# The second layer's sample rows, projected for one head pair at a time in fp32 column tiles, with an own order of a step for each engine

## The chip, the cores and the metric

The kernel runs on one core of a Trainium2 chip. The metric is the device time of one execution in microseconds (us). A time for the kernel is the median of its runs.

## The reference

One inference step of a two-layer trunk. There are 512 prompt frames (four tiles of 128 rows) and 32 sample frames that continue a stream with 128 cached frames. Layer 1 is stick-breaking attention with 16 heads. Layer 2, which the change touches, is latent attention with 8 heads:

```python
latent = rms_norm(a[..., :KV_LORA], g_kv_a)                       # 544 rows x 512, and 128 cached rows
kv = (latent @ w_kv_b).reshape(bsz, t_len, MLA_HEADS, MLA_NOPE + MLA_V)
k_nope, v = rms_norm(kv[..., :MLA_NOPE], g_knope), kv[..., MLA_NOPE:]
qa = rms_norm(proj[..., :Q_LORA], g_qa)                            # 544 rows x 512
q = (qa @ w_q_b).reshape(bsz, t_len, MLA_HEADS, MLA_QK)            # 128 + 64 columns for a head
qn = rms_norm(q[..., :MLA_NOPE], g_qn)
qp = rope(rms_norm(q[..., MLA_NOPE:], g_qp), pos)
o = mla_attend(q, k_nope, kpe_all, v, t0)                          # softmax, chunk-causal mask
x = x + gated_out(o, gate, w_o)
```

Prompt rows attend to the prompt; the 32 sample rows attend to the 128 cached rows and to themselves.

## The kernel before, in words

All engines run lists that are written out by hand; semaphores hold them together. The second layer goes through its 8 heads in four pairs (`MP`). A step attends pair p and, between the pieces of that, projects pair p + 1 (`AHEAD` kinds of the list). Before step 0 stands the fill, p = -1, which only projects pair 0; the last step, p = 3, only attends and mixes in the output product. One list, `FILL_D`, `STEP_D` or `LAST_D`, is read by all engines for one kind of step (`order_d`), each engine taking its part of each entry.

Projection goes by chunks. A chunk is a query product ("Q", tile t) or a key-value product ("K", tile t) of 128 rows; `CD` is their number. Each is a sum over four k of three matmuls in split precision (`three`: high by high, high by low, low by high), 384 columns wide for Q, 512 for K. Before, there are 11: Q0 to Q4 and K0 to K5, where tile 4 (`NT`) has the 32 sample rows in 128 columns and tile 5 (`TT`) the cached rows. A chunk then passes through the engines: ScalarE squares it (and copies the values of K), VectorE sums and averages ("Q" and "K" in its list), GpSimd raises to the power -1/2 (`rms_d`), VectorE scales ("N" with the chunk's number; for Q also the rotary part), TensorE turns it with transposes into the bank `XB` ("X" for Q, "Y" for K, "P" for a K turn of the pair that is about to be attended), ScalarE empties that bank (`xev_d`), which the next turn waits for. Products alternate between two PSUM banks, four in the fill (`chunk_bank`, `chunk_free`).

Attention has nine units for a pair: unit 0 the sample rows of both heads, then for each head four query tiles with 512, 384, 256 and 128 keys. "S" is the score product on TensorE, the maximum on VectorE and the exponential on ScalarE; "R" is VectorE's scaling; "T" is the turn of the probabilities and its evacuation; "O" the product with the values and VectorE's gating.

Weights of a pair (`WD` = 896 columns by four k) are loaded on SP's queue into the one tile `raw` by eight DMAs (`load_heads`), and split by ScalarE (`whi`) and VectorE (`wlo`) in four pieces, "W" in the list, two steps ahead. Before, a piece of `raw` is free for the next load as soon as it is split. The form of small fp32 products in column tiles is already in the kernel, for the sample rows of the first layer (`sample_k`) and of the final product (`last_sample`), where four groups of 32 output partitions take the 32 rows against four column blocks of unsplit weights.

Of the kernel before, what the change touches and what calls it, by code (L numbers as in the profile page):

```python
# [64 lines left out]
for _g in range(G_D, G_OB):  # L65
# [48 lines left out]
TURN = {"Q": "X", "K": "Y"}  # L114
STEP_D = [("Q", 0), ("P", 5), ("N", 0), ("K", 0), ("S", 0), ("N", 1), ("R", 0), ("Q", 1), ("X", 0), ("S", 1),
# [6 lines left out]

FILL_D = []
for _j, _chunk in enumerate(CHUNKS):
    FILL_D.append(_chunk)
    if _j:
        FILL_D.append(("N", _j - 1))
    if _j in (2, 4, 6, 8):
        FILL_D.append(("W", (_j - 2) // 2))
    if _j > 2:  # L130
        FILL_D.append((TURN[CHUNKS[_j - 3][0]], CHUNKS[_j - 3][1]))
FILL_D += [("N", CD - 1)] + [(TURN[CHUNKS[_j][0]], CHUNKS[_j][1]) for _j in (CD - 3, CD - 2)]


LAST_D = [("P", TT),
# [17 lines left out]
AHEAD = {"C", "M", "G", "X", "Z", "Q", "K", "Y", "N"}  # L153


def order_d(p):

    return FILL_D if p < 0 else STEP_D if p + 1 < MP else LAST_D

# [13 lines left out]
def build(nc, a, out, scratch):  # L173
# [19 lines left out]
    with ExitStack() as ctx:  # L193
# [23 lines left out]
        chunk_mask = keep("chunk_mask", [P, P], BF16)  # L217
        g_qk = keep("g_qk", [P, 2, 2, HD])
        g_q = keep("g_q", [P, QK])
# [14 lines left out]
        sq_pe = keep("sq_pe", [P, ROPE])  # L234
        pe_tmp = keep("pe_tmp", [P, 3, ROPE])
        ssq = keep("ssq", [P, 2, 4])
# [225 lines left out]
        def chunk_bank(q, par, c):  # L462

            return (PRJ + TRB)[c % 4] if q == 0 else PRJ[(par + c) % 2]
# [798 lines left out]
        def _(act):  # L1263
# [279 lines left out]
            for n in range(2 * NH):  # L1543
# [4 lines left out]
                if n == 1:  # L1548
                    qa_hi(TT - 1)
# [818 lines left out]
```

## Time and profile before

| what | before |
|---|---|
| median of 3 runs | 775.38 us (775.18 to 775.95) |
| the profiled execution | 774.07 us, span 772.3 us |
| TensorE busy | 737.0 us, 95% of the span |
| VectorE, ScalarE, GpSimd busy | 56%, 42%, 15% |
| TensorE's share of the chain that ended last | 87% |
| granted clock, mean | 0.997 |

The span is the time from the first to the last instruction of the profiled execution; the execution's time also holds what lies around it. Busy shares are of the span. The chain that ended last is followed back from the last instruction, at each step to what released it. Times of rows are in us from the start of the span; a matmul's start comes before the end of the one ahead of it, as matmuls are pipelined.

### The profile page before, as it was taken

The numbers are of one execution on the slowest core, as the hardware profiler recorded it, in microseconds if no ns is written. First come the engines' busy times: TensorE is split into PE (matmuls) and PEld (weight loads), VectorE is DVE, ScalarE is ACT, GpSimd is POOL, SyncE is SP. The second block draws the span as 40 slices with busy tenths as digits, with TensorE's granted clock in tenths as the row PEclk, the third lists the DMA queues.
The fourth block names the chain that finished last, engine by engine and source line by source line (L and its number), as shares of the span: only waits on it lengthen the run. The fifth ranks groups of instructions, "written<-read, shape, count | busy, mean of one in ns | idle before, by whom it ended". The sixth has DMA issues, their size and how long they took to land.

```text
span 772.3 us, 13646 instructions
## 1 busy us (share of the span) xinstructions
PE 737.0 (95%) x4769; PEld 609.8 (79%) x4769; DVE 433.8 (56%) x1068; ACT 323.5 (42%) x824; POOL 117.2 (15%) x184
## 2 busy tenths in 40 slices
PE   5999999999999999999997999999999999999996
PEld 4888888888888887688896799987766777665685
DVE  5637575767675757642346434176665665655433
ACT  7354445454445444415625433243443442444421
POOL 3212011111111111000112101332111111120011
PEclk9999999999999999999999999999999999999998
DMA  8441323222222223070342313311010020013303
GB/s 243 123 140 39 107 58 90 64 82 63 81 63 82 75 72 107 33 224 28 143 147 92 118 55 96 97 48 48 25 48 24 15 70 27 0 42 108 111 1 115
DMA packets 69721, 61.95 MB, mean 80 GB/s; under 512 B 7560, under 2 KB 56224, under 8 KB 69664
## 3 DMA queue, kind: packets, MB, share of 16 engines
q1 hardware_dynamic: 69664, 61.20, 25.3%
q8 instruction: 34, 0.56, 0.3%
q14 instruction: 23, 0.19, 0.1%
HBM read 51.02 MB, written 10.17 MB: 79 GB/s over the span
## 4 chain that ended last, share of the span: by engine, by line
PE 87%; DVE 6%; ACT 3%; issue 2%; POOL 1%; DMA 1%; SPq 0%; DVEq 0%; POOLq 0%; ACTq 0%
PE bank L492 17%; PE bank L494 16%; PE bank L493 16%; PE bank L793 3%; PE bank L827 3%; PE bank L803 3%; PE bank L837 2%; PE bank L1107 2%; PE bank L1135 2%; PE bank L839 2%; PE bank L838 2%; PE bank L1152 2%; PE bank L1154 2%; PE bank L1153 2%; PE bank L1105 2%; PE bank L705 2%
## 5 line engine op out<-in xcount | busy, mean ns | idle before, releaser
L492 PE MATMUL bank<-whi,hthi 128*128 128x384 f32 (+3 forms) x376 | 130.1, 346 | 4.2 <-DVE wlo L1898 3.5
L494 PE MATMUL bank<-whi,htlo 128*128 128x384 f32 (+3 forms) x376 | 125.5, 334 | 0.0
L493 PE MATMUL bank<-wlo,hthi 128*128 128x384 f32 (+3 forms) x376 | 125.4, 334 | 0.0
L492 PEld LDWEIGHTS bank<-whi,hthi 128*128 128x128 f32 x376 | 70.7, 188 | 10.2 <-issue 7.6
L492 PE MATMUL bank<-hthi,whi 128*128 128x272 f32 x256 | 75.2, 294 | 0.0
L494 PE MATMUL bank<-hthi,wlo 128*128 128x272 f32 x256 | 73.5, 287 | 0.0
L493 PE MATMUL bank<-htlo,whi 128*128 128x272 f32 x256 | 73.5, 287 | 0.0
L494 PEld LDWEIGHTS bank<-whi,htlo 128*128 128x128 f32 x376 | 70.6, 188 | 1.7
L493 PEld LDWEIGHTS bank<-wlo,hthi 128*128 128x128 f32 x376 | 70.8, 188 | 1.5
L1270 ACT ACTIVATE whi<-raw,g_col 128x512 fp32r<-128x512 f32 (+2 forms) x104 | 65.3, 687 | 15.6 <-PE bank L839 15.6
L1898 DVE SCALAR_TENSOR_TENSOR wlo<-raw,g_col,whi 128x512 fp32r<-128x512 f32 (+2 forms) x104 | 68.5, 708 | 5.0 <-ACT whi L1270 5.0
L1747 POOL TENSOR_TENSOR rstd<-msq,neg_half 128x4 f32<-128x4 f32 x32 | 36.1, 1129 | 220.1 <-DVE msq L1948 220.1
L1821 POOL TENSOR_TENSOR rstd<-msq,neg_half 128x2 f32<-128x2 f32 (+1 forms) x44 | 36.9, 838 | 153.2 <-DVE msq L2194 153.2
L2003 DVE TENSOR_TENSOR_SCAN left<-stay,seen 128x512 f32<-128x512 f32 (+3 forms) x64 | 52.4, 818 | 2.2 <-ACT stay L1383 2.1
L492 PEld LDWEIGHTS bank<-hthi,whi 128*128 128x128 f32 x256 | 48.1, 188 | 1.2 <-issue 1.2
L493 PEld LDWEIGHTS bank<-htlo,whi 128*128 128x128 f32 x256 | 48.2, 188 | 0.0
L494 PEld LDWEIGHTS bank<-hthi,wlo 128*128 128x128 f32 x256 | 48.1, 188 | 0.0
L2008 DVE TENSOR_TENSOR wgt<-left 128x512 f32<-128x512 f32 (+4 forms) x72 | 34.0, 473 | 22.7 <-PE bank L803 20.4
L1403 ACT ACTIVATE wt<-bank 128x512 f32<-128x512 f32 (+3 forms) x64 | 27.1, 443 | 44.6 <-PE bank L803 44.5
L1595 ACT ACTIVATE prob<-bank,neg_max 128x512 f32<-128x512 f32 (+4 forms) x36 | 18.4, 512 | 56.3 <-DVE neg_max L2247 56.3
L492 PE MATMUL bank<-whi,lath 128*128 128x512 f32 x96 | 39.4, 410 | 0.0
L1902 DVE TENSOR_TENSOR wlo<-raw,whi 128x1024 fp32r<-128x1024 f32 (+1 forms) x28 | 32.0, 1163 | 12.4 <-ACT whi L1274 12.4
(220 smaller groups left out, 1533.5 us busy)
## 6 DMA issues: line engine op xcount, KB each, us to landing
raw<-in_w_in_a SPq DMA_DIRECT2D x64, 256.0 KB, 3.8
raw<-in_w_in_b SPq DMA_DIRECT2D x24, 256.0 KB, 3.0
raw<-in_w_o_a SPq DMA_DIRECT2D x16, 256.0 KB, 3.2
raw<-in_w_kv_b SPq DMA_DIRECT2D x16, 256.0 KB, 3.0
raw<-in_w_o_b SPq DMA_DIRECT2D x16, 256.0 KB, 3.4
raw<-in_w_q_b SPq DMA_DIRECT2D x16, 192.0 KB, 2.4
x_in<-in_x_prompt SPq DMA_DIRECT2D x4, 512.0 KB, 5.3
out<-qkn SPq DMA_DIRECT2D x8, 256.0 KB, 2.4
```

What stands on the lines that cost most here:

```text
L492: eng.matmul(dst, st[0], mv[0], start=(k == 0), stop=False)
L493: eng.matmul(dst, st[0], mv[1], start=False, stop=False)
L494: mm = eng.matmul(dst, st[1], mv[0], start=False, stop=(k == n - 1))
L793: pe.matmul(SCR[(par + u) % 2][:, 0:(i + 1) * P], qkt[r, par, 0, i * P:(i + 1) * P], qkt[r, par, 1, 0:(i + 1) * P], start=True, stop=True) ...
L1270: last = nc.scalar.activation(hi, w, ACT.Copy, scale=scale)
L1403: nc.scalar.activation(wt[:, i % 2, 0:i + 1, h, :], TRB[ub][:, 0:(i + 1) * P].rearrange("p (j c) -> p j c", j=i + 1), ACT.Copy).then_inc(s ...
L1747: nc.gpsimd.tensor_tensor(rstd[:, sl, :], msq[:, sl, :], neg_half[:, :], ALU.pow).then_inc(s_rs, 1)
L1821: nc.gpsimd.tensor_tensor(rstd[:, sl, 0:w], msq[:, sl, 0:w], neg_half[:, 0:w], ALU.pow).then_inc(s_rs2, 1)
L1898: last = v.scalar_tensor_tensor(out=lo, in0=w, scalar=scale, in1=hi.bitcast(F32), op0=ALU.mult, op1=ALU.subtract)
L1902: v.tensor_tensor(wlo[slot][:, c], raw[:, c], whi[slot][:, c].bitcast(F32), ALU.subtract).then_inc(s_lo, 1)
L2003: v.tensor_tensor_scan(out=left[0:r, ub, SEQ - n:SEQ][:, ::-1], data0=back, data1=mask[:, ::-1], initial=1.0, op0=ALU.mult, op1=ALU.max).t ...
L2008: v.tensor_tensor(wgt[0:r, ub, 0:n], left[0:r, ub, SEQ - n + 1:SEQ + 1], left[0:r, ub, SEQ - n:SEQ], ALU.subtract).then_inc(s_wgt, 1)
```

## The change

The sample rows leave the split-precision chunks. For each pair there is one new chunk, "B", first in its step: the 32 rows of latent and of query latent are kept unsplit (`smp_t`), and `sample_d` multiplies them on TensorE with the unsplit weights in `raw`, in fp32, as column tiles of 32 output partitions: for each k four matmuls of 128 columns (keys of two heads, unrotated query parts of two heads), then for each k three (rotary query parts, values of two heads). Its rows have 128 partitions (four groups), so ScalarE needs three squares with accumulators, VectorE a norm of its own (`sample_norm_d`), and TensorE one turn, "Z", for keys and queries. The chunks are now ten: B, Q0, K0 to Q3, K3 and the cached rows' K5. Q4 and K4 are gone, and so are the halves of the sample tile in the splits of the latent (`lat_hi`, `lat_lo`, `qa_hi`, `qa_lo`).

The one list of a step becomes three, for TensorE, ScalarE and VectorE (GpSimd reads VectorE's). The last two turns of a pair, those of K3 and K5, are deferred: they stand as "P" behind B at the head of the next step. `load_heads` waits until the B of the pair before has read `raw`. `FILL_D` gets its weight pieces later (behind chunks 5, 7, 8, 9 where it was 2, 4, 6, 8).

```diff
-CD = TT + LT
-CHUNKS = [(w, t) for t in range(LT) for w in "QK" if (w, t) != ("Q", TT)]
+CHUNKS = [("B", NT)] + [(w, t) for t in range(NT) for w in "QK"] + [("K", TT)]
+CD = len(CHUNKS)
...
-STEP_D = [("Q", 0), ("P", 5), ("N", 0), ("K", 0), ("S", 0), ("N", 1), ("R", 0), ("Q", 1), ("X", 0), ("S", 1),
...
+PE_D = [chunk(0), ("P", NT - 1), ("P", TT), chunk(1), ("S", 0), ("S", 1), turn(0), chunk(2), ("T", 0), ("S", 2),
+        ("T", 1), turn(1), chunk(3), ("O", 0), ("S", 3), ("T", 2), turn(2), chunk(4), ("S", 4), ("T", 3), turn(3),
+        chunk(5), ("T", 4), ("S", 5), ("O", 1), turn(4), chunk(6), ("S", 6), ("T", 5), turn(5), chunk(7), ("S", 7),
+        ("T", 6), turn(6), ("S", 8), chunk(8), ("T", 7), ("T", 8), chunk(9), turn(7), ("O", 2)]
+ACT_D = [chunk(0), ("P", NT - 1), ("P", TT), chunk(1), ("S", 0), turn(0), ("S", 1), chunk(2), ("T", 0), ("W", 0),
+         ("S", 2), ("T", 1), turn(1), chunk(3), ("S", 3), ("T", 2), turn(2), ("W", 1), chunk(4), ("S", 4), ("T", 3),
+         turn(3), chunk(5), ("T", 4), ("W", 2), ("S", 5), turn(4), chunk(6), ("T", 5), ("S", 6), turn(5), chunk(7),
+         ("T", 6), ("S", 7), turn(6), ("S", 8), ("W", 3), chunk(8), ("T", 7), ("T", 8), chunk(9), turn(7)]
+DVE_D = [chunk(0), ("N", 0), ("S", 0), chunk(1), ("R", 0), ("S", 1), ("N", 1), ("R", 1), chunk(2), ("S", 2), ("N", 2),
+         ("W", 0), ("R", 2), chunk(3), ("O", 0), ("S", 3), ("N", 3), ("R", 3), chunk(4), ("S", 4), ("N", 4), ("R", 4),
+         ("W", 1), chunk(5), ("S", 5), ("N", 5), ("R", 5), ("O", 1), ("W", 2), chunk(6), ("S", 6), ("N", 6), ("R", 6),
+         chunk(7), ("S", 7), ("N", 7), ("R", 7), ("S", 8), ("R", 8), chunk(8), ("N", 8), ("W", 3), chunk(9), ("N", 9),
+         ("O", 2)]
...
-    if _j in (2, 4, 6, 8):
-        FILL_D.append(("W", (_j - 2) // 2))
+    if _j in (5, 7, 8, 9):
+        FILL_D.append(("W", (5, 7, 8, 9).index(_j)))
...
-FILL_D += [("N", CD - 1)] + [(TURN[CHUNKS[_j][0]], CHUNKS[_j][1]) for _j in (CD - 3, CD - 2)]
+FILL_D += [("N", CD - 1), turn(CD - 3)]
...
-LAST_D = [("P", TT),
+LAST_D = [("P", NT - 1), ("P", TT),
...
+                if m:
+                    sp.wait_ge(s_proj2, CD * (m - 1) + 1)
...
+            def sample_d(q, par):
+
+                b = chunk_bank(q, par, 0)
+                chunk_free(q, 0)
+                for k in range(KL):
+                    pe.wait_ge(s_raw[k], raw_count(G_D + q))
+                    w = raw[:, k * WD:(k + 1) * WD]
+                    for j, c0 in enumerate((WQ, WQ + NOPE + VD, 0, QK)):
+                        pe.matmul(b[j * SMP:(j + 1) * SMP, 0:P], smp_t[:, j // 2, k, :], w[:, c0:c0 + P],
+                                  start=(k == 0), stop=(k == KL - 1), skip_group_check=True)
+                for k in range(KL):
+                    w = raw[:, k * WD:(k + 1) * WD]
+                    ropes = w[:, 0:WQ].rearrange("p (h d) -> p h d", h=2)[:, :, NOPE:QK]
+                    for j, (m, mv) in enumerate(((1, ropes), (0, w[:, WQ + NOPE:WQ + NOPE + VD]),
+                                                 (0, w[:, WD - VD:WD]))):
+                        mm = pe.matmul(b[j * SMP:(j + 1) * SMP, P:2 * P], smp_t[:, m, k, :], mv,
+                                       start=(k == 0), stop=(k == KL - 1), skip_group_check=True)
+                mm.then_inc(s_proj2, 1)
...
+                if what == "Z":
+                    pe.wait_ge(s_nrm2, SQ * q + 1)
+                    pe.wait_ge(s_dve2, CD * q + c + 1)
+                    if begun(CD * q + c):
+                        pe.wait_ge(s_xev2, CD * q + c)
+                    pe.transpose(XB[:, 0:P], qn2[:, 1, 0:P], ident[:, :])
+                    pe.transpose(XB[:, P:P + SMP], qn2[0:SMP, 1, P:2 * P], ident[0:SMP, 0:SMP]).then_inc(s_xp2, 1)
+                    return
...
+                if what == "B":
+                    if begun(CD * q + c - 1):
+                        act.wait_ge(s_mean2, CD * q + c - 1)
+                    nc.scalar.activation(sqd[:, 0:P], b[:, 0:P], ACT.Square, accum_out=ssq[:, c % 2, 0:1])
+                    for h in range(2):
+                        r = slice(P + h * ROPE, P + (h + 1) * ROPE)
+                        last = nc.scalar.activation(sqd[0:SMP, r], b[0:SMP, r], ACT.Square,
+                                                    accum_out=ssq[0:SMP, c % 2, 2 + h:3 + h])
+                    last.then_inc(s_act2, 1)
+                    return
...
-            for m in range(2):
-
-                pool.wait_ge(s_latm, TT)
-                nc.gpsimd.memset(qat[m][:, KL * TOK:QFLAT].bitcast(F32), 0.0).then_inc(s_zeros_d, 1)
...
+            def sample_norm_d(q, par, sl, b):
+
+                r = slice(0, SMP)
+                n3 = 3 * SQ * q
+                for h in range(2):
+                    last = v.scalar_tensor_tensor(out=pe_tmp2[r, 0, h * ROPE:(h + 1) * ROPE],
+                                                  in0=b[r, P + h * ROPE:P + (h + 1) * ROPE],
+                                                  scalar=rstd[r, sl, 2 + h:3 + h],
+                                                  in1=g_q[r, NOPE:QK], op0=ALU.mult, op1=ALU.mult)
+                last.then_inc(s_rope2, 1)
+                v.scalar_tensor_tensor(out=qn2[:, 1, 0:P], in0=b[:, 0:P], scalar=rstd[:, sl, 0:1], in1=g_heads[:, :],
+                                       op0=ALU.mult, op1=ALU.mult)
+                for h in range(2):
+                    last = v.tensor_copy(v2[r, par, h, NT, :], b[(h + 1) * SMP:(h + 2) * SMP, P:2 * P])
+                last.then_inc(s_dve2, 1)
...
```

## Rows read from the trace of the kernel before

**Rows 1.** The page's first part: busy us, share of the span, instructions.

```profile
PE 737.0 (95%) x4769; PEld 609.8 (79%) x4769; DVE 433.8 (56%) x1068; ACT 323.5 (42%) x824; POOL 117.2 (15%) x184
```

**Rows 2.** Stretches (fill, step 0): length, busy us of PE, PEld, DVE, ACT, POOL; clock; DMA.

```profile
499.60:531.20 31.60, 30.27 (x160) 26.34 (x158) 23.39 (x84) 13.04 (x31) 9.46 (x12) 1.00 0.19 60
531.20:584.80 53.60, 52.03 (x253) 38.08 (x253) 32.27 (x113) 22.80 (x61) 9.21 (x11) 1.00 0.11 35
```

**Rows 3.** Timeline of TensorE in step 0: start, duration, line, output<-inputs, count, [idle before<-releaser].

```profile
561.64 0.23 PE L1109 MATMUL bank<-chunk_mask,ident_b 128*128 128x128 bf16 x1
562.73 0.33 PE L1119 MATMUL bank<-ident,prob 128*128 128x128 f32 x1 [0.86 <-DVE prob L2255]
...
572.61 0.60 PE L1105 MATMUL bank<-k2t,q2t 128*128 128x256 f32 x2
...
574.08 0.48 PE L492 MATMUL bank<-whi,lath 128*128 128x512 f32 x1
...
576.90 0.38 PE L1084 MATMUL bank<-ident,kn 128*128 128x128 f32 x2
...
578.07 0.48 PE L492 MATMUL bank<-whi,lath 128*128 128x512 f32 x1
...
580.89 0.49 PE L1084 MATMUL bank<-ident,qn 128*128 128x128 f32 x3
581.90 0.33 PE L1119 MATMUL bank<-ident,prob 128*128 128x128 f32 x1 [0.51 <-DVE prob L2255]
582.43 0.41 PE L1084 MATMUL bank<-ident,kn 128*128 128x128 f32 x2 [0.20 <-ACT q2t L1580]
...
584.83 0.42 PE L492 MATMUL bank<-whi,qat 128*128 128x384 f32 x1
...
587.02 0.38 PE L1084 MATMUL bank<-ident,kn 128*128 128x128 f32 x2
587.16 0.48 PE L492 MATMUL bank<-whi,lath 128*128 128x512 f32 x1
```

**Rows 4.** Timeline of TensorE, the fill's end and step 0's first chunk.

```profile
528.62 0.38 PE L1084 MATMUL bank<-ident,kn 128*128 128x128 f32 x2
...
531.19 0.41 PE L492 MATMUL bank<-whi,qat 128*128 128x384 f32 x1
...
533.35 0.38 PE L1084 MATMUL bank<-ident,kn 128*128 128x128 f32 x2
```

**Rows 5.** Timeline of TensorE around the final sample product's first half.

```profile
703.77 0.49 PE L1119 MATMUL bank<-ident,prob 128*128 128x128 f32 x3
704.19 1.96 PE L1164 MATMUL bank<-raw,sg 128*32 128x128 f32 x64
706.07 0.49 PE L1105 MATMUL bank<-k2t,q2t 128*128 128x128 f32 x2
```

**Rows 6.** Timeline of VectorE in step 0: the norm of Q0; a maximum.

```profile
536.15 0.48 DVE L2217 SCALAR_TENSOR_TENSOR pe_tmp<-bank,rstd,g_q 128x64 f32<-128x64 f32 x2 [1.12 <-POOL rstd L1821]
...
537.79 0.41 DVE L2191 TENSOR_REDUCE ssq<-sqd 128x2 f32<-128x256 f32 x1
...
580.55 0.28 DVE L2247 TENSOR_REDUCE neg_max<-bank 128x1 f32<-128x128 f32 x1
```

**Rows 7.** Timeline of ScalarE in the fill.

```profile
523.14 0.95 ACT L1274 ACTIVATE whi<-raw 128x896 fp32r<-128x896 f32 x1
...
528.82 0.38 ACT L1567 ACTIVATE sqd<-bank 128x256 f32<-128x256 f32 x1 [2.04 <-PE bank L494]
...
529.36 0.39 ACT L1585 ACTIVATE k2t<-bank 128x256 f32<-128x256 f32 x1
```

**Rows 8.** Timeline of TensorE at the head of the last step.

```profile
692.65 0.38 PE L1084 MATMUL bank<-ident,kn 128*128 128x128 f32 x2
693.60 0.43 PE L1097 MATMUL bank<-k2t,q2t 128*32 128x160 f32 x2 [0.57 <-ACT k2t L1585]
```

**Rows 9.** The page's DMA issues: count, KB each, median us to landing.

```profile
raw<-in_w_kv_b SPq DMA_DIRECT2D x16, 256.0 KB, 3.0
```

More of the change, by code:

```diff
@@ L123 @@
 FILL_D = []
-for _j, _chunk in enumerate(CHUNKS):
-    FILL_D.append(_chunk)
+for _j in range(CD):
+    FILL_D.append(chunk(_j))
     if _j:
         FILL_D.append(("N", _j - 1))
-    if _j in (2, 4, 6, 8):
-        FILL_D.append(("W", (_j - 2) // 2))
+    if _j in (5, 7, 8, 9):
+        FILL_D.append(("W", (5, 7, 8, 9).index(_j)))
     if _j > 2:
-        FILL_D.append((TURN[CHUNKS[_j - 3][0]], CHUNKS[_j - 3][1]))
-FILL_D += [("N", CD - 1)] + [(TURN[CHUNKS[_j][0]], CHUNKS[_j][1]) for _j in (CD - 3, CD - 2)]
@@ L135 @@
-LAST_D = [("P", TT),
+        FILL_D.append(turn(_j - 3))
+FILL_D += [("N", CD - 1), turn(CD - 3)]
+LAST_D = [("P", NT - 1), ("P", TT),
           ("S", 0), ("R", 0), ("H", 0), ("S", 1), ("R", 1), ("H", 1), ("T", 0), ("S", 2), ("R", 2),
@@ L150, in gain_row, with order_d @@
     return None
-AHEAD = {"C", "M", "G", "X", "Z", "Q", "K", "Y", "N"}
-def order_d(p):
-    return FILL_D if p < 0 else STEP_D if p + 1 < MP else LAST_D
+AHEAD = {"C", "M", "G", "X", "Z", "Q", "K", "Y", "N", "B"}
+def order_d(p, step):
+    return FILL_D if p < 0 else step if p + 1 < MP else LAST_D
 def rope_tables():
@@ L1169, in step_d @@
             def step_d(p, par, att=True, ahead=True):
-                for what, n in order_d(p):
+                for what, n in order_d(p, PE_D):
                     if what in AHEAD:
@@ L1621, in step_d @@
             def step_d(p, par, att=True, ahead=True):
-                for what, n in order_d(p):
+                for what, n in order_d(p, ACT_D):
                     if what in AHEAD:
@@ L1817, in rms_d @@
                 c = CHUNK_D[what, t]
[L1818 to L1819 removed]
+                sl = c % 2
+                w = 2 if what == "K" else 4
                 pool.wait_ge(s_mean2, CD * q + c + 1)
@@ L1824, in step_d @@
             def step_d(p, par, ahead=True):
-                for what, n in order_d(p):
-                    if what in "QK" and ahead:
+                for what, n in order_d(p, DVE_D):
+                    if what in "BQK" and ahead:
                         rms_d(p + 1, 1 - par, what, n)
@@ L2203, in norm_d @@
                 dve.wait_ge(s_act2, CD * q + c + 1)
-                before = CD * q + (CHUNK_D[what, t - 2] + 1 if t > 1 else 0)
+                if what == "B":
+                    before = CD * (q - 1) + CHUNK_D["Q", NT - 1] + 1
+                elif t > 1:
+                    before = CD * q + CHUNK_D[what, t - 2] + 1
+                else:
+                    before = CD * q + (1 if (what, t) == ("Q", 1) else 0)
                 if begun(before):
@@ L2214, in norm_d @@
                     return
-                n3 = 3 * (TT * q + t)
+                n3 = 3 * (SQ * q + t + 1)
+                if what == "B":
+                    sample_norm_d(q, par, sl, b)
+                    return
                 for h in range(2):
@@ L2274, in step_d @@
             def step_d(p, par, att=True, ahead=True):
-                for what, n in order_d(p):
+                for what, n in order_d(p, DVE_D):
                     if what == "W":
@@ L2281, in step_d @@
                         split_piece(g, n, g % 2, COLS[g])
-                    elif what in "QK" and ahead:
+                    elif what in "BQK" and ahead:
                         sums_d(p + 1, 1 - par, what, n)
```

101 lines of the change are left out of this document (73 added, 28 removed), and 6 rows, old and new, of the table STEP_D.

## The prediction

> **What bounds the kernel now.** I read the busy shares first, then a table of stretches, then the order of TensorE's work in one step. TensorE is busy 95% of the span and the next engine, VectorE, 56% [rows 1]. The change touches the second layer, and there the table shows the same picture: from 499.6 to 531.2 (the fill, where pair 0 is projected and nothing is attended) TensorE is busy 30.27 of 31.6 us, and in step 0 (531.2 to 584.8) 52.03 of 53.6, while VectorE has 23.4 and 32.3, ScalarE 13.0 and 22.8 [rows 2]. All five steps follow each other on TensorE, so time taken off its in-order list comes off the end, and a wait put into it is added. The granted clock is 1.00 in both stretches, so no part of the sum rests on the clock.
>
> What TensorE waits for is seen in step 0's timeline [rows 3]. Times there are starts, and since matmuls overlap I count from start to next start. Three places stand out. Unit 4's turn starts at 562.73, where the mask matmul before it, started at 561.64, would have let it start near 561.7: 1.0 lost to VectorE's scaling. Unit 8's turn starts at 581.90, 0.8 after the three transposes of 580.89. The last K turn starts at 582.43, 0.4 after that. So a step holds about 2.2 of waits. The fill ends with 2.1 of them: from the end of the turn at 528.62 (0.14 of work) to step 0's first product at 531.19 are 2.43 us with only two turns of 0.35 in them [rows 4].
>
> **The change part by part.** *Removed from TensorE, in the fill and in steps 0 to 2:* the query chunk of the sample tile (twelve 384-column matmuls, 584.83 to 587.02: 2.19), its key chunk (twelve of 512, as 574.08 to 576.90: 2.82) and their turns (two transposes 0.14, 587.02 to 587.16, so three about 0.21) [rows 3]. That is 5.36 for each of the four.
>
> *Added:* chunk B, 28 fp32 matmuls in eight groups of four or three column tiles. The kernel already has this form: the final sample product, 32 matmuls (64 records) in eight groups of four, starts at 704.19 and lets the next start at 706.07, 1.88 us [rows 5]. Three in a group should take what four take, as the groups follow each other on the same tiles. With 0.1 for the entry I take 2.0. From above, were nothing overlapped, 28 times the 0.49 of a pair of full-width records [rows 5] would be 13.7. I take the near end, since shape, source tile and stationary width are the same. Its turn, two transposes, is 0.2.
>
> On entering and leaving such tiles the rows say this: the tiles start 0.42 after the start of three transposes that last 0.49, so before those have ended, and the score matmul at 706.07 starts before the tiles end at 706.15 [rows 5]. The Trainium skill, TensorEngine Tiling, Key Properties, says that changing the tiling mode drains TensorE. By that rule each B would pay twice; at the 0.1 that the rows leave for an entry this is an estimate of 0.4 us more in all. The rows show nothing at the exit, so that stays out of the sum.
>
> *Old waits.* Unit 4's turn now stands behind chunk Q2 and ahead of the next score, with 2.2 of cover, so its 1.0 goes. The last K turn moves to the next step, so its 0.4 goes. Unit 8's wait I work out anew. All chunks take their rows through ScalarE's square, VectorE's sums, GpSimd's power and VectorE's norm. Pair 1's chunk Q0 ends where the next turn starts, 533.35 [rows 4], and its norm starts at 536.15 and holds VectorE to 537.79 [rows 6]: 2.8 and 1.64. VectorE's new list has chunk Q3's norm, unit 7's scaling (0.5, as an estimate), unit 8's maximum in that order; from that maximum to the turn's start are 1.35 (580.55 to 581.90) [rows 3, 6]. That is 2.8 + 1.64 + 0.5 + 1.35 = 6.3 after Q3. TensorE has by then only a score and a turn (572.61 to 574.08: 1.47), a turn, a score and a turn (576.90 to 578.07: 1.17) and chunk K3 (2.82) [rows 3], 5.5 in all. Unit 8's wait stays, at 0.8 (bounds 0 and 1.6).
>
> *A new wait at the head of steps 0 to 2.* TensorE's list begins with B, the deferred turn of K3, the deferred turn of K5. The second may not write its bank until ScalarE has emptied the first, and ScalarE's list puts B's three squares ahead of that. Two operations of 256 columns hold ScalarE 0.54 (528.82 to 529.36) [rows 7]; B's three are of 128, 64 and 64, but each is followed by the read of its accumulator, so I take 0.7 (bounds 0.5 and 1.4). Then 0.39 for the evacuation [rows 7] and 0.25 of signalling at both ends, an estimate: 1.3 after B, where TensorE needs 0.14. I take 1.2 lost per step; 0 if ScalarE had done the squares under other work, 1.9 at the upper bound.
>
> *The fill's end.* FILL_D puts the fourth weight piece behind the last chunk, so ScalarE does K5's square and copy (528.82 to 529.36, begun 0.2 after the chunk's end at 528.62), a piece of 0.95, and only then empties K2's turn (0.39) [rows 4, 7]. Q3's turn, which waits for that, comes 1.9 later than TensorE could. VectorE, with 23.4 us of work in the old fill [rows 2] and less in the new, is not later.
>
> *Last step.* It now starts with two turns in series where there was one. From the old one to the score that needs it are 0.95 (692.65 to 693.60) [rows 8]: 0.95 more.
>
> *Loads.* SP now starts a pair's eight loads only when the B of the pair before has read the raw tile. A load lands 3.0 after issue [rows 9], so eight in a row are there some 6 to 9 us after B, an estimate; the first piece is split behind unit 0's turn some 9 us into a step (a query and a key chunk and two scores), in the fill after the sixth chunk, about 15. Behind it in SP's queue wait only later weights. Hidden; if not, up to one landing, 3.0, per step. VectorE's copies for B's norm (nine operations; taken like a query chunk's norm, at most 1.64 and two copies) lie under Q0 and two scores, over 5 us. The latent's sample split and the removed memsets are off the path: 0, at most 0.5 of gain.
>
> **The sum.** Fill up to step 0's first query chunk: -5.36 + 2.0 + 0.2 - 2.1 + 2.0 (pair 1's B, now there) + 1.9 + 1.2 + 0.15 (K5's turn) = 0.0. Steps 0 and 1: -5.36 + 2.0 + 0.2 - 2.2 + 1.2 + 0.8 = -3.36 each. Step 2, which runs no B behind it: -5.36 + 0.2 - 2.2 + 0.8 = -6.56. Last step +0.95. Together -12.3. The profiled execution took 774.07 (span 772.3), the median of the runs is 775.38, 1.3 higher; I subtract from each alike: 761.8 for a profile, 763.1 for the median, 763 in round numbers.
>
> **The rivals.** *Fewer waits:* if the new lists hide what I found at the step heads and at unit 8, 3 x 1.2 + 3 x 0.8 + 1.9 = 7.9 more go: 755. For it speaks that each engine has its own list; against it, that the three waits come from the lists as written. *More waits:* VectorE is busy 60% of a step and is a link of every chain; a norm put ahead of a score's maximum could hold a turn back by 1.64 at one or two more places in each of three steps, 5 to 10 us: 768 to 773. My walk through the lists found slack of 0.4 or more at the others, which speaks against it. *The tiles don't overlap:* B reads 64-column pieces with a stride and mixes two stationary sets, which the row of the final sample product doesn't show. Run one after another, B takes up to 13.7, and four of them add up to 47 us to the forecast, near 810; it turns slower than before from 5.1 per B on (2.0 + 12.3 / 4). Equal shapes speak against it. *Nothing gained:* the waits take all of 12.3, an extra 4 in each of three steps; nothing in the rows is so late.
>
> **How the numbers follow.** The forecast's own range is 759 to 767: B 1.9 to 2.3 four times, and the bounds of the two waits. Chances: forecast 0.64, fewer waits 0.13, more waits 0.13, nothing gained 0.03, slower 0.07. For eight in ten I reach from 757 to 769. A change within 0.2% (1.6 us) can't be told from none. Faster 0.90, same 0.03, slower 0.07.
>
> **What would show it.** Right: 28 matmuls on the raw tile in about 2 us, four times; steps of about 50.2 instead of 53.6; a wait of about 1.2 between the two turns at a step's head, released by ScalarE's evacuation of the first; unit 8's turn still waiting for VectorE; a fill no shorter than before. Wrong: B near 5 us or more, TensorE waiting for weight pieces or for B's turn, or steps free of waits.

## The result, and the profile after

The changed kernel takes 771.32 us (median of 16 runs, 764.05 to 773.25) where the kernel before takes 775.29 (median of 16, 773.62 to 776.62): a ratio of 0.9931, interval 0.9909 to 0.9952. It is faster, but by 4.0 us, not by the 12.3 of the sum; the forecast of 763 and the end of its range, 769, are both below the median. The runs of the changed kernel spread over 9 us, three times as far as those of before, and their times follow the mean granted clock of TensorE: 764.05 and 764.14 at 0.997, 767.2 at 0.991, 769 at 0.989, 771.3 to 772.3 at 0.985 or 0.986, 773.0 and 773.3 at 0.983. The traced execution took 771.32 (span 769.5, clock 0.985).

First the busy shares of the changed kernel, which look like those of [rows 1]:

```profile
PE 735.8 (96%) x4885; PEld 604.0 (78%) x4885; DVE 427.2 (56%) x1050; ACT 321.6 (42%) x834; POOL 114.2 (15%) x178
```

Only 1.2 us of TensorE's busy time are gone. The table of stretches says why: fill, step 0, and the stretch from the last step's first score to its first output product (columns as in [rows 2]; the clock is the third value from the right).

```profile
499.50:533.00 33.50, 30.92 (x256) 26.70 (x256) 22.41 (x83) 13.49 (x41) 9.08 (x12) 1.00 0.18 60
533.00:583.50 50.50, 49.16 (x283) 35.25 (x283) 30.89 (x106) 22.21 (x63) 8.19 (x10) 1.00 0.11 37
683.05:704.10 21.05, 21.05 (x114) 11.59 (x114) 6.96 (x17) 5.82 (x15) 0.58 (x2) 0.59 0.03 5
```

The same stretch in the kernel before, with the same work in it:

```profile
693.60:707.00 13.40, 13.40 (x116) 7.86 (x116) 6.79 (x17) 5.60 (x15) 0.56 (x2) 1.00 0.03 9
```

Step 0 is 3.1 us shorter. The last stretch is 7.7 longer, with TensorE recorded busy throughout, at a mean clock of 0.59. A finer table shows the course of it:

```profile
680.00:682.00 2.00, 1.24 (x8) 0.81 (x6) 0.62 (x3) 0.38 (x1) 1.56 (x5) 1.00 0.80 275
682.00:684.00 2.00, 1.39 (x8) 0.61 (x8) 0.58 (x1) 0.38 (x1) 1.32 (x5) 1.00 0.27 63
684.00:686.00 2.00, 2.00 (x6) 0.43 (x4) 0.74 (x3) 0.97 (x3) 0.00 (x0) 0.74 0.10 26
686.00:701.00 15.00, 15.00 (x41) 8.18 (x44) 6.02 (x15) 4.39 (x13) 0.00 (x0) 0.50 0.00 0
701.00:704.00 3.00, 3.00 (x68) 2.61 (x66) 0.20 (x1) 0.46 (x1) 0.00 (x0) 0.83 0.02 5
```

Half of 2.4 GHz, 1.2, is granted for at least the 15 us of the fourth row, and TensorE was idle for 1.4 us of the first two rows, ahead of the fall in the third. What it did there, against [rows 8], its timeline says:

```profile
680.86 0.38 PE L1135 MATMUL bank<-ident,kn 128*128 128x128 f32 x2
682.04 0.44 PE L1135 MATMUL bank<-ident,kn 128*128 128x128 f32 x2 [0.80 <-DVE kn L2325]
683.05 0.43 PE L1148 MATMUL bank<-k2t,q2t 128*32 128x160 f32 x2 [0.56 <-ACT k2t L1653]
...
684.57 1.72 PE L1156 MATMUL bank<-k2t,q2t 128*128 128x512 f32 x2
686.22 2.07 PE L1158 MATMUL bank<-kpet,q2t 64*128 64x512 f32 x2
```

That is the deferred turn of K3, a wait of 0.80 for VectorE's norm of K5, its turn, a wait of 0.56 for ScalarE, four narrow scores still at the pace of before (0.36 to 0.39 from start to start, as there), and from 684.57 on the scores at half speed. The wait for the norm is not in the forecast. K3 and K5 have the same buffer (`kn2[:, t % 2]`, both odd), so K5 may not be scaled before K3 has been turned, and K3's turn is now deferred.

The starts of TensorE's landmarks in both traces give the whole account:

| stretch | before | after | difference | forecast |
|---|---|---|---|---|
| the fill, from its first product to step 0's first query product | 499.59 to 531.19 | 500.79 to 532.82 | +0.43 | 0.0 |
| step 0 | to 584.83 | to 583.33 | -3.13 | -3.36 |
| step 1 | to 638.51 | to 633.82 | -3.19 | -3.36 |
| step 2, to the last step's first turn | to 692.65 | to 680.86 | -7.10 | -6.56 |
| to the first score | to 693.60 | to 683.05 | +1.24 | +0.95 |
| to the first output product | to 706.95 | to 704.16 | +7.76 | 0 |
| to the end of the span | to 772.3 | to 769.5 | 0.0 | 0 |

The first five rows come to -11.75, where the forecast had -12.3. The sixth gives 7.76 of it back, which leaves -4.0, the difference of the medians. The two spans differ by only 2.8, since the traced execution of after began the fill 1.2 later. The 1.2 come of a second place where the clock falls, and it is not of the change: in both kernels TensorE waits 2.85 us for a split weight piece near 420, and behind that wait the clock was 1.00 in the trace of before, but 0.53 and 0.61 from 422 to 424 and from 424 to 426 in that of after. Of the 18 traces of this document 14, of old and changed kernels, show a fall between 420 and 428.

### The profile page after: what moved, and what is told of

The parts are those of the page before. It is cut to its first block, busy times and chain, and to the rows that moved or that the text cites. A ratio compares the mean times of both kernels' runs of the same rounds, so it can differ in the third digit from the quotient of the medians.

```text
span 769.5 us, 13849 instructions
## 1 busy us (share of the span) xinstructions
PE 735.8 (96%) x4885; PEld 604.0 (78%) x4885; DVE 427.2 (56%) x1050; ACT 321.6 (42%) x834; POOL 114.2 (15%) x178
## 4 chain that ended last, share of the span: by engine, by line
PE 88%; DVE 5%; ACT 2%; issue 1%; POOL 1%; DMA 1%; SPq 0%; DVEq 0%; POOLq 0%; ACTq 0%
PE bank L513 16%; PE bank L515 15%; PE bank L514 15%; PE bank L1158 3%; PE bank L818 3%; PE bank L852 3%; PE bank L828 3%; PE bank L862 2%; PE bank L1156 2%; PE bank L864 2%; PE bank L863 2%; PE bank L1187 2%; PE bank L1204 2%; PE bank L1206 2%; PE bank L1205 2%; PE bank L730 2%
## 5 line engine op out<-in xcount | busy, mean ns | idle before, releaser
L1885 POOL TENSOR_TENSOR rstd<-msq,neg_half 128x4 f32<-128x4 f32 (+1 forms) x40 | 34.1, 852 | 144.5 <-DVE msq L2277 130.3
L513 PE MATMUL bank<-whi,lath 128*128 128x512 f32 x80 | 33.1, 413 | 0.0
L862 PE MATMUL bank<-whi,gthi 128*128 128x512 f32 x80 | 32.9, 411 | 0.0
```

Of the source, the lines that this page charges most:

```text
L513: eng.matmul(dst, st[0], mv[0], start=(k == 0), stop=False)
L862: pe.matmul(b, st[0], mv[0], start=(k == 0), stop=False)
L1885: nc.gpsimd.tensor_tensor(rstd[:, sl, 0:w], msq[:, sl, 0:w], neg_half[:, 0:w], ALU.pow).then_inc(s_rs2, 1)
```

## The experiments

A run counts here as one in which the clock fell when it took 3 us or more over the fastest of its kernel, at a mean clock of 0.991 or less. Three of the runs so counted are traced (the changed kernel, its repeat, the old kernel with four copies), and each shows 0.50 for some 17 us behind the last head; for the others that place is inferred from time and mean clock. The experiments ran on several chips, which I name by number where a reading compares two of them; a ratio is always to the kernel before on the same chip.

**The changed kernel again.**

> The changed kernel itself, unedited, beside the others on one chip. Its 16 runs so far took 764.1 to 773.3 us, and their time goes with the mean granted clock of TensorE (0.997 to 0.983). Expected by both theories: about 771 us, clock about 0.985, and in the profile the half clock for some 15 us behind the head of the last step, if this run falls where most did.

771.38 us (764.11 to 773.07, 12 runs), clock 0.985 in the trace, 0.50 from 686 to 702 us. With the first 16 runs, the clock fell in 22 of 28; on this chip (2) in 8 of 12.

**One turn at the last head.**

```diff
+PE_2 = PE_D[:-1] + [turn(8), ("O", 2)]
+ACT_2 = ACT_D + [turn(8)]
-LAST_D = [("P", NT - 1), ("P", TT),
+LAST_D = [("P", TT),
...
-                for what, n in order_d(p, PE_D):
+                for what, n in order_d(p, PE_2 if p + 2 == MP else PE_D):
...
-                for what, n in order_d(p, ACT_D):
+                for what, n in order_d(p, ACT_2 if p + 2 == MP else ACT_D):
```

> The changed kernel with one edit: the turn of the last pair's K tile 3 goes into step 2, ahead of its last product, so that the last step's head holds one turn, as in the kernel before. Theory: the two turns in series at the last step's head (TensorE waits 0.80 us, does two short transposes, waits 0.56 us) let the clock fall to half for the next 15 us, which costs about 7.8 us. Then here the clock stays at 1.00 behind the head and the time is 763 to 764 us (the 764.1 us that the changed kernel took where its clock was 0.997, less up to 1.2 us for the turn gone from the head, plus what the turn's own wait costs in step 2). Rival: the clock falls for another reason (the own orders' quicker steps, or the sample unit itself): then still about 771 us at a clock of about 0.985.

764.30 us (763.89 to 765.05), clock 0.996 or 0.997 in all 4 runs, on the same chip 2; ratio 0.987 (0.9855 to 0.9884). TensorE's timeline still holds as much waiting, 0.90 and 0.56, but 2.3 us of full-width products lie between:

```profile
680.00 0.41 PE L1138 MATMUL bank<-ident,kn 128*128 128x128 f32 x2 [0.90 <-ACT q2t L1651]
680.24 2.32 PE L1190 MATMUL bank<-wt,v 128*128 128x512 f32 x8
682.40 0.38 PE L1138 MATMUL bank<-ident,kn 128*128 128x128 f32 x2
683.35 0.43 PE L1151 MATMUL bank<-k2t,q2t 128*32 128x160 f32 x2 [0.56 <-ACT k2t L1656]
```

**The head filled: both waits, the first, the second.**

```diff
-LAST_D = [("P", NT - 1), ("P", TT),
+LAST_D = [("P", NT - 1), ("V", 512), ("P", TT), ("V", 256),
...
+                        elif what == "V":
+                            pe.wait_ge(s_act2, CD * p + CD - 1)
+                            pe.matmul(PRJ[0][:, 0:n], ident[:, :], kpet[:, 0:n], start=True, stop=True)
```

> The changed kernel with two matmuls added at the last step's head, whose results nothing uses: 512 columns behind the turn of K tile 3 and 256 behind that of the past tile. Both waits stay in their place, but TensorE works in them. Theory: the idle head is what lets the clock fall, so with TensorE busy the clock stays at 1.00 and the time is about 764 us; the added matmuls lie inside waits of 0.80 and 0.56 us and may lengthen the head by up to 0.5 us. Rival (the order of the work behind the head, or the steps ahead of it, lets the clock fall): still about 771 us.

> The changed kernel with the one added matmul of 512 columns in the first of the head's two waits (behind the turn of K tile 3), its result unused; the second wait stays idle. If both gaps together let the clock fall: about 764 us, clock 0.996. If the second gap alone does it: about 771, 0.985. By the runs with one turn at the head, whose second gap was idle too and whose clock stayed at 0.996, the first is expected.

> The changed kernel with the one added matmul of 256 columns in the second of the head's waits (behind the turn of the past tile), its result unused; the first wait stays idle. If both gaps together let the clock fall: about 764 us, clock 0.996. If the first, longer gap (0.80 us behind the step's thin end) is enough: about 771, 0.985.

764.03 us (763.55 to 764.69), 763.26 (762.37 to 764.46) and 762.57 (762.35 to 763.84), clock 0.996 to 0.999 in all 12 runs. With both filled, TensorE works through the head:

```profile
682.08 0.38 PE L1135 MATMUL bank<-ident,kn 128*128 128x128 f32 x2
682.30 1.02 PE L1239 MATMUL bank<-kpet,ident 128*128 128x512 f32 x2
683.27 0.44 PE L1135 MATMUL bank<-ident,kn 128*128 128x128 f32 x2
683.54 0.60 PE L1239 MATMUL bank<-kpet,ident 128*128 128x256 f32 x2
684.27 0.43 PE L1148 MATMUL bank<-k2t,q2t 128*32 128x160 f32 x2
```

Work that does nothing makes the kernel 7 to 9 us faster (part of the 9 is the other place: in the trace of the last of the three the clock stayed at 1.00 near 420 too). The first of the three ran on chip 2, beside the unedited kernel, and differs from it only in the idleness of the head: that idleness is what lets the clock fall, and the work behind the head does not do it without. That the second wait alone does not lower the clock is shown by the kernel before, which always has it (0.57), and by the run with one turn at the head. For the first wait alone it is likely but not shown: the two versions with one wait filled ran on chip 14, where the unedited changed kernel did not run and where none of the versions that did has a counted fall.

**Two turns in the old kernel.**

```diff
+STEP_2 = [s for s in STEP_D if s != ("Y", 4)]
-LAST_D = [("P", TT),
+LAST_D = [("P", NT), ("P", TT),
...
-    return FILL_D if p < 0 else STEP_D if p + 1 < MP else LAST_D
+    return FILL_D if p < 0 else STEP_D if p + 2 < MP else STEP_2 if p + 1 < MP else LAST_D
```

> The kernel before with one edit: the turn of K tile 4 of the last pair is deferred from step 2 into the last step, so that the old kernel's last step begins with two turns in series, as the changed kernel's does. Theory: two turns in series let the clock fall, whatever the orders of the steps ahead: about 1 us for the longer head, less up to 0.5 us for the turn gone from step 2, and the half clock for some 15 us behind it, +7 to +8: 782 to 784 us at a clock of about 0.985 in most runs. Rival (the new steps' tighter work ahead of the head, or their other order, is what lets the clock fall): about 775.5 us, clock 0.996 as before.

776.35 us (776.24 to 776.66), clock 0.995 or more in all 10 runs: a miss. Two turns in series did not lower the clock here, on chip 14. The timeline shows what else differs from the changed kernel: K4 and K5 have different buffers there, and the first wait is 0.41, for ScalarE, not 0.80.

```profile
694.03 0.38 PE L1086 MATMUL bank<-ident,kn 128*128 128x128 f32 x2
694.82 0.41 PE L1086 MATMUL bank<-ident,kn 128*128 128x128 f32 x2 [0.41 <-ACT k2t L1587]
695.79 0.43 PE L1099 MATMUL bank<-k2t,q2t 128*32 128x160 f32 x2 [0.56 <-ACT k2t L1587]
```

**The other buffer.** In the changed kernel, with both turns left deferred:

```diff
-out=kn2[:, t % 2, h * NOPE:(h + 1) * NOPE]
+out=kn2[:, t % 2 if t < TT else 0, h * NOPE:(h + 1) * NOPE]
...
-                    before = CD * q + CHUNK_D[what, t - 2] + 1
+                    before = CD * q + CHUNK_D[what, t - 2 if t < TT else t - 3] + 1
```

(and the same index where the turn reads).

> The changed kernel with one edit: the past tile's normalised rows go into the other of the two buffers, so that their norm no longer waits for the deferred turn of K tile 3. Both turns stay deferred and in series. By the runs so far two turns in series did not lower the clock of the old kernel (waits of 0.41 and 0.56 us) nor that of the kernel with the turn ahead of the sample rows (0.56 and 0.56); they did with 0.80 and 0.56. Theory now: the wait of 0.80 us comes of the shared buffer, and that wait close before the second one is what lowers the clock. Expected here: waits of 0.56 and 0.56, clock 0.996 in most runs, 763 to 764.5 us (0.25 us less at each of four heads than the 764.1 of the changed kernel at full clock). Rival (the changed kernel's steps ahead of the head matter, not this wait): about 771 us in most runs.

763.47 us; five of 6 runs 763.19 to 763.82 at 0.996 or 0.997, one 771.4 at 0.985. TensorE's timeline at a step's head, and at the last:

```profile
581.89 0.44 PE L1135 MATMUL bank<-ident,kn 128*128 128x128 f32 x2
583.17 0.41 PE L1135 MATMUL bank<-ident,kn 128*128 128x128 f32 x2 [0.85 <-ACT k2t L1653]
...
680.94 0.38 PE L1135 MATMUL bank<-ident,kn 128*128 128x128 f32 x2
681.88 0.41 PE L1135 MATMUL bank<-ident,kn 128*128 128x128 f32 x2 [0.57 <-ACT k2t L1653]
682.86 0.43 PE L1148 MATMUL bank<-k2t,q2t 128*32 128x160 f32 x2 [0.56 <-ACT k2t L1653]
```

With 0.23 us less waiting at the last head, five of 6 runs are 8 us faster than the changed kernel's median. Two things weaken that: the unedited changed kernel did not run on this chip (4), and the run of 771.4, if it fell at the head as its time and clock suggest, shows that 0.80 is not needed for a fall. At a step's head the wait stays at 0.85 and only its releaser changes; the 0.25 at each head that I expected came at one.

**The old kernel with the changed one's waits.** The two deferred turns, and K5 in K4's buffer:

```diff
-                before = CD * q + (CHUNK_D[what, t - 2] + 1 if t > 1 else 0)
+                before = CD * q + (CHUNK_D[what, t - 2 if t < TT else t - 1] + 1 if t > 1 else 0)
...
-out=kn2[:, t % 2, h * NOPE:(h + 1) * NOPE]
+out=kn2[:, t % 2 if t < TT else 0, h * NOPE:(h + 1) * NOPE]
```

> The kernel before with K tile 4's turn of the last pair deferred, as in the run before, and the past tile's normalised rows in the buffer of K tile 4, so that their norm waits for that turn. The old kernel's last head should then have the same two waits as the changed one's (0.80 and 0.56 us). Theory: with them the clock falls in most runs: +0.4 us for the longer wait and +7 to +8 us behind it: about 784 us, clock about 0.985. Rival (what lowers the clock lies in the changed kernel's work ahead of its head): about 776.5 to 777 us, clock 0.996.

> The old kernel with two turns in one buffer once more, for its trace: in the profile before, the clock had stayed up. If this execution is one of the slower ones (782 us and more), the theory expects the half clock in it behind the last head, from the score of unit 0 on, and nowhere else more than before; the rival expects it in another stage.

The waits are 0.80 and 0.57. Of 12 runs five took 782.2 to 784.7 at a clock of 0.985 or 0.987, seven 775.4 to 777.0; the traced one of them was of the second kind, and so was the one traced again (775.30 at 0.999), so their traces don't show the fall. To make it come oftener, copies on ScalarE lengthen the second wait:

```diff
                             xev_d(p, par, "Y", n)
+                            if n == NT:
+                                act.wait_ge(s_sum2, CD * MP)
+                                nc.scalar.activation(sqd[:, :].rearrange("p (j c) -> p j c", j=3), ident[:, :].unsqueeze(1).to_broadcast([P, 3, P]), ACT.Copy)
+                                nc.scalar.activation(qn2[:, :, :].rearrange("p s (j c) -> p (s j) c", c=P), ident[:, :].unsqueeze(1).to_broadcast([P, 6, P]), ACT.Copy)
```

> The old kernel with the two turns in one buffer, as in the run before it of that name, and two copies of 384 and 768 columns on ScalarE between its evacuations of the two turns, into scratch that nothing reads any more. They lie partly under the first wait and make the second one longer: some 1.2 to 1.4 us where it was 0.57. Theory (the shorter the work between the head's waits and the longer the waits, the oftener the clock falls): it falls in most runs where it fell in 5 of 12, and the profile then shows the half clock behind the last head: 783 to 786 us, clock about 0.985. Rival (the falls of the 5 runs had another cause than the head): about 777.5 us in most runs, clock 0.996, and only the 0.6 to 0.8 us of the longer wait are lost.

> The old kernel with two turns in one buffer and three copies (384, 768 and 768 columns) on ScalarE between its evacuations of the two turns, into scratch that nothing reads any more. The run before showed that 384 and 768 columns end under the first wait, so that the second one stayed at 0.58. The third copy, by the 0.83 us that 768 columns took there, makes the second wait about 1.3 us. Theory: with waits of 0.80 and 1.3 the clock falls in most runs, more often than in the 5 of 12 with 0.80 and 0.57, and the profile shows the half clock behind the last head: 784 to 786 us, clock about 0.985. Rival (the falls had another cause than the head): about 777.5 us in most runs.

> The old kernel with waits of 0.80 and 1.31 us at its last head once more, for its trace: 4 of its 5 runs took 786.7 to 788.0 us, the traced one 777.0. If this execution is one of the slower ones, the theory expects the half clock behind the last head, from the score of unit 0 on, for some 15 to 20 us, and the rest of the span as before; the rival expects it in another stage.

> The old kernel with two turns in one buffer and one more copy of 768 columns on ScalarE between its evacuations of the two turns (four now, into scratch that nothing reads any more): the second wait becomes some 2.0 to 2.1 us where it was 1.31. Theory: the clock falls in all or nearly all runs, the traced one too, and the trace shows the half clock from the score of unit 0 on and the rest of the span as before: 787 to 789 us. Rival: the trace of a slower run shows the fall in another stage.

The first pair of copies ended under the first wait and lengthened nothing (0.58): a miss as a longer wait, and a repeat of the kernel before it, with 778.14 us (774.80 to 784.80, 10 runs). Its traced run took 778.41 at a clock of 0.993, and there the trace shows the half clock only near 420 (0.50 from 422 to 426), nowhere behind the last head. With one and two more copies of 768 columns the second wait is 1.31 and 2.05:

```diff
+                                act.wait_ge(s_av2, 3 * (MP - 1))
+                                nc.scalar.activation(v2[:, 1 - par, 0, :, :], ident[:, :].unsqueeze(1).to_broadcast([P, LT, P]), ACT.Copy)
```

(the fourth copy is the same into the other half of `v2`). The four copies took 787.34 us (782.51 to 788.10), the three 776.96 once traced, 777.47 traced again, and 786.7 to 788.0 in the other four. The kernel with four shows in its trace what the others could not, TensorE's timeline and the stretches:

```profile
695.26 0.38 PE L1086 MATMUL bank<-ident,kn 128*128 128x128 f32 x2
696.44 0.44 PE L1086 MATMUL bank<-ident,kn 128*128 128x128 f32 x2 [0.80 <-DVE kn L2219]
698.93 0.43 PE L1099 MATMUL bank<-k2t,q2t 128*32 128x160 f32 x2 [2.05 <-ACT k2t L1587]
```

```profile
696.00:698.00 2.00, 0.44 (x2) 0.20 (x2) 0.98 (x3) 2.00 (x4) 0.63 (x3) 1.00 0.17 49
698.00:700.00 2.00, 1.07 (x6) 0.41 (x6) 0.00 (x0) 0.78 (x2) 0.00 (x0) 1.00 0.00 0
700.00:702.00 2.00, 2.00 (x5) 0.57 (x4) 0.82 (x4) 1.00 (x3) 0.00 (x0) 0.64 0.00 0
702.00:717.00 15.00, 15.00 (x37) 8.04 (x36) 5.78 (x14) 4.33 (x11) 0.00 (x0) 0.50 0.01 2
717.00:719.00 2.00, 2.00 (x65) 1.92 (x64) 0.36 (x1) 0.49 (x1) 0.00 (x0) 0.84 0.00 0
719.00:780.00 61.00, 58.73 (x318) 43.64 (x306) 24.19 (x44) 16.83 (x41) 3.75 (x11) 1.00 0.28 97
```

The same fall in the same place, in a kernel that has nothing of the change but two waits at the head, the second of them 2.05 where the changed kernel has 0.56. All runs together:

| the last head's waits (us) | kernel | clock fell in | chip | runs in which it fell |
|---|---|---|---|---|
| 0.41 and 0.56 | old, two turns | 0 of 10 | 14 | |
| 0.80 and 0.57 | old, one buffer (with the run of 0.58) | 9 of 23 | 4 (5 of 12), 9 (4 of 11) | 779.9 to 784.8 |
| 0.80 and 1.31 | old, three copies | 4 of 6 | 9 (4 of 5), 10 (0 of 1) | 786.7 to 788.0 |
| 0.80 and 2.05 | old, four copies | 4 of 4 | 12 | 782.5 to 788.1 |
| 0.80 and 0.56 | changed | 22 of 28 | 2 (8 of 12), the rest not recorded | 767.2 to 773.3 |
| 0.57 and 0.56 | changed, other buffer | 1 of 6 | 4 | 771.4 |
| 0.56 and 0.56 | changed, K3's turn ahead of B (below) | 0 of 4 | 14 | |
| one turn, 0.56 | changed, one turn; K3's turn within the step (below) | 0 of 9 | 2 | |
| both filled | changed | 0 of 4 | 2 | |
| one filled | changed | 0 of 8 | 14 | |

For the four copies, whose fastest run is itself at 0.989, the fall is read from the clock of 0.983 to 0.989. Three counted runs lie just at the bound of 0.991 (767.17 and 767.20 of the changed kernel, 779.88 of the old); a fall near 420 alone brought the traced run of 778.41 to 0.993, so these three may owe more to that place. None of the nine falls with 0.80 and 0.57 in the old kernel is traced.

**K3's turn ahead of B.** With the other buffer for K5:

```diff
-PE_D = [chunk(0), ("P", NT - 1), ("P", TT),
+PE_D = [("P", NT - 1), chunk(0), ("P", TT),
```

(ScalarE's list likewise).

> The changed kernel with K tile 3's deferred turn ahead of the sample rows' product on TensorE and ScalarE, and the other buffer for the past tile's normalised rows: the product of 1.9 us then lies between the two turns, in the place of the wait of 0.85 us. The last step has no such product, so its two turns and waits stay. Theory: 0.85 us less at the head of each of three steps, but the turn of K tile 3 may then wait for its own norm at the end of the step (up to 0.9 us, which would leave nothing); the clock falls behind the last head as in the changed kernel: 768.5 to 771 us, clock about 0.985. If the turns of the steps' heads have a part in the clock's fall at the last, the clock is higher here.

762.03 us (761.08 to 762.80), clock 0.993 to 0.997 in 4 runs. A step is 49.39 (582.46 to 631.85 from K5's turn to K5's turn) where the changed kernel's is 50.49 (583.09 to 633.58): 1.10 less, above what I expected. The last head's two waits are 0.56 each, that of [rows 8] twice, and the clock stays up there; I had expected it to fall (these runs are of chip 14 again). In this trace the clock fell elsewhere, and briefly: to 0.50 from 530 to 532, behind the fill's two waits of 1.73 and 0.67.

**K3's turn within the step.** Only the past tile's turn is deferred, with the other buffer; the fill's last weight piece goes behind its last turn.

```diff
-        ("T", 6), turn(6), ("S", 8), chunk(8), ("T", 7), ("T", 8), chunk(9), turn(7), ("O", 2)]
+        ("T", 6), turn(6), ("S", 8), chunk(8), ("T", 7), ("T", 8), turn(7), chunk(9), turn(8), ("O", 2)]
...
-FILL_D += [("N", CD - 1), turn(CD - 3)]
+FILL_D += [("N", CD - 1), turn(CD - 3), ("W", 3)]
```

> The changed kernel with K tile 3's turn inside each step, behind the past tile's product, so that only the past tile's turn is deferred; the past tile's normalised rows have the other buffer. Only the fill still hands on K tile 3's turn, and its last weight split stands behind its last turn. Theory: each step's head loses the wait of P5 behind P3 (1.29 us less the turn's own 0.3 to 0.4, three times), the last step's head is one turn, and the clock stays at 1.00: 760 us, between 758 and 763. Rival on the clock: it falls all the same, then about 768. Rival on the move: the turn inside the step waits for the VectorE norm of K tile 3 as long as it did at the head, and nothing is gained: 764.

760.09 us (758.48 to 761.34, 5 runs), ratio 0.981 (0.9795 to 0.9826): the fastest version here, 15 us under the kernel before. K3's turn has K5's product to wait under, a step is 49.40, and the stretch behind the last head takes 13.34 us at a clock of 1.00.

**The tiles with one list of a step.**

```diff
+ONE_D = [("B", NT), ("P", TT), ("N", 0), ("Q", 0), ("K", 0), ("S", 0), ("N", 1), ("N", 2), ("R", 0), ("Z", NT), ("Q", 1), ("X", 0),
...
+         ("S", 7), ("R", 7), ("T", 6), ("Y", 3), ("W", 3), ("S", 8), ("R", 8),
+         ("T", 7), ("K", 5), ("N", 9), ("T", 8), ("O", 2)]
+PE_D = ACT_D = DVE_D = ONE_D
...
-LAST_D = [("P", NT - 1), ("P", TT),
+LAST_D = [("P", TT),
```

(and in the fill K3's turn is not handed on either).

> The changed kernel's tiles (sample rows as their own fp32 product from unsplit weights, 10 groups) with the old way of ordering: one list of a step for TensorE, ScalarE and VectorE, the old kernel's with the two groups of tile 4 and the turn taken out, the new group and its turn put in, and only the past tile's turn deferred. It tells what the tiles alone bring. The products of tile 4 that are gone, less the new group, are worth 2.3 to 2.6 us for each of three steps and the fill by the sum of the prediction; if the own orders bring little, the time is 765 to 767 us at a clock of 0.996. If the own orders carry the gain (the one list lets TensorE wait for the new group's norm and turn), 769 to 774.

778.62 us (777.13 to 782.00, 9 runs), slower than before by a ratio of 1.0045 (1.0029 to 1.0062), and outside both ranges. TensorE's waits from 495 to 710 us:

```profile
PE bank L1165 <- DVE prob L2368: 5.7, 10, 1.1
PE bank L508 <- DVE v L2288: 3.7, 3, 1.2
PE bank L508 <- DVE qn L2335: 2.9, 3, 1.0
```

K0's product waits 1.2 for VectorE to have taken B's values out of the bank, three times, Q1's product 1.0 for a query's norm, and probabilities' turns wait ten times. The clock has a part in the time here too: in this trace (mean 0.991) it was 0.50 from 422 to 426, behind the wait near 420, and again from 544 to 546, behind K0's and Q1's waits. The list is one of many that could be written; it shows that what the tiles remove is not there for the taking while one list puts a norm of VectorE ahead of a product.

## Why the prediction was wrong

*The step that failed* is a sentence of the first part: "The granted clock is 1.00 in both stretches, so no part of the sum rests on the clock." It was read off the kernel before for the fill and step 0, and carried over to the last step of the changed one, whose head the change itself makes idle twice. The second half of it is the step "Last step ... 0.95 more": it priced the second turn as time, not as idleness of TensorE, and it took the wait from [rows 8] (0.57), where the shared buffer makes it 0.80. What the runs show in its place: behind the two waits the clock was 0.50 for some 17 us, and the stretch from the first score to the first output product took 21.11 us where it had taken 13.35, 7.76 that the sum has at nothing. With both waits filled that is gone. None of the rivals had the clock in it; that the time of *more waits*, 768 to 773, holds the median of 771.32 is luck. In the six runs in which the clock did not fall by the rule above, the changed kernel takes 764.1 to 764.5, and 765.9 once (at 0.995): 1 to 3 us over the forecast.

*The sum of the work and the waits* was right to 0.6 of 12.3, in part since errors cancel: the fill took 0.43 more than forecast, step 2 0.54 less. B takes 1.88 us (579.93 to 581.81 in the timeline; 2.0 taken):

```profile
579.93 1.08 PE L1088 MATMUL bank<-raw,smp_t 128*32 128x128 f32 x32
580.83 1.05 PE L1095 MATMUL bank<-raw,smp_t 128*32 128x128 f32 x24
581.81 0.44 PE L1135 MATMUL bank<-ident,kn 128*128 128x128 f32 x2
583.09 0.41 PE L1135 MATMUL bank<-ident,kn 128*128 128x128 f32 x2 [0.85 <-DVE kn L2325]
```

Three matmuls in a group do cost what four do (0.98 for 24 records, 0.90 for 32), and no drain is seen at the entry or the exit, as the rows of [rows 5] had it: the Trainium skill's rule in TensorEngine Tiling, Key Properties, would have added 0.4 in all by the estimate there, and this trace does not show it.

*The wait at a step's head* (1.2 taken): K5's turn comes 1.28 after K3's, 1.1 more than the 0.2 that a turn takes. ScalarE's part was sized right:

```profile
531.43 0.28 ACT L1619 ACTIVATE sqd<-bank 128x128 f32<-128x128 f32 x1 [1.41 <-PE bank L1095]
...
532.08 0.36 ACT L1653 ACTIVATE k2t<-bank 128x256 f32<-128x256 f32 x1
533.03 0.38 ACT L1653 ACTIVATE k2t<-bank 128x256 f32<-128x256 f32 x1 [0.59 <-PE bank L1135]
```

The squares hold it 0.65 (0.7 taken). The trace names VectorE's norm as the releaser, but the other buffer showed that the two end together: with the norm out of the way the wait was 0.85 again.

*Unit 8's wait* stayed: 0.49 of idle in each step against 0.51 in [rows 3]. It is the only wait left within a step, so unit 4's went as forecast. *The fill's end* lost 1.73 (1.9 taken), for the reason given:

```profile
528.97 0.52 PE L1135 MATMUL bank<-ident,qn 128*128 128x128 f32 x3 [1.73 <-ACT k2t L1653]
```

*The loads* are hidden: SP starts them at 531.42 right behind B, and from the fill on TensorE waits nowhere for `raw` or a split piece. *Fewer waits* did not come, nor *more waits* in its places, *the tiles don't overlap* is refuted by the 1.88, and *nothing gained* was wrong in its place but came nearest in its effect: two thirds of the gain were given back, at one place and by the clock.

What stays open: why, with the same two waits, the clock falls in 22 of 28 runs of the changed kernel and in 9 of 23 of the old one, and why it falls in one run and not in the next of the same kernel. The stretch ahead of the head differs between the kernels, and so do the chips that they ran on; no version ran on all of them. How much of the fall is owed to the 0.80 in place of 0.57 is open for the same reason.

## What to carry to other kernels

A place where TensorE idles briefly twice in close succession, at a thin spot of a dense kernel, is to be priced by the clock as well as by its length: here a fall behind 1.36 us of waiting cost 7.8 in the trace. Where the times of a kernel spread, sort the runs by their mean granted clock, find the stretch of a trace where it is 0.50, and put work into the waits ahead of it or between them. When a turn is deferred, look up who else has its buffer.

## What the runs showed of the hardware

The clock can fall after much less idleness than I had thought: behind waits of 0.80 and 0.56 us with one turn of 0.2 between them, ahead of narrow scores, in 22 of 28 runs. In the old kernel it fell in 9 of 23 runs, 4 of 6 and 4 of 4 with a second wait of 0.57, 1.31 and 2.05 us; so few runs, on different chips, suggest that a longer wait makes it likelier and do not show it. With both waits filled it never fell (0 of 4, against 8 of 12 unfilled on the same chip). The same idleness does not always do it: with waits of 0.80 and 1.31 us both traces have the clock at 1.00 behind the head, and behind the wait of 2.85 near 420 it fell in 14 of 18 traces.

How long it stays down differs by place. Behind the last head it came back only after some 17 us, though TensorE is recorded busy all that time, and in all three traces it rose while the sixty-four short records of the final sample product ran. Behind the fill of one experiment it came back within 4 us, while B ran, and near 420 after some 3 to 7 us of full-width products (3.4 in the changed kernel's trace, 6 to 7 in that of the old kernel with the first pair of copies; estimates from the half-speed products there).

The Trainium skill, TensorE: Matmul & The Clock Gate, Part 1, says that the gate goes by how busy TensorE has lately been and that one kernel's runs differ in where it switches. The falls behind idleness agree with the first, and the changed kernel at 764.1 and at 773.3 with the second; the 17 us at 0.50 with TensorE recorded busy throughout do not fit the first, as the profile counts busy.
